# TensorE takes attention steps in pairs: scores of two, values of two, sums of two

### Which function is being tuned?

```python
oa = diff_attention(qa, [ka, cache_a_k], [va, cache_a_v], lam, lam_init, g_subln)   # A: values 128 wide
ob = gqa_attention(qb, [kb, cache_b_k], [vb, cache_b_v])                            # B: values 64 wide
oc = neighbourhood_attention(qc, kc, vc, cache_c_k, cache_c_v, rel_bias)            # C: 2-D window, bias

# in each of them
s = einsum('bqhgd,bkhd->bhgqk', q, k) * scale     # C adds the bias
p = softmax(s)
o = einsum('bhgqk,bkhe->bqhge', p, v)
# A alone: o = rmsnorm(o1 - lam * o2) * (1 - lam_init)
```

### What does the change do?

The loop over steps now advances by two. In each turn TensorE issues the scores of two steps, then the values of the two steps before them, then the sums of those two. `pe_sums` is split from `pe_values`. LAG of A goes from 3 to 2, which also moves the epilogue on ScalarE and VectorE one step forward; the order on those two engines is otherwise as before.

```diff
-LAG = {"A": 3, "B": 2, "C": 2}
+LAG = {"A": 2, "B": 2, "C": 2}
@@ pe_values
                         pe.matmul(ps[64 * x:64 * x + 64, 4 + g % 2, q0:q0 + n], Vt(kt, c, c + 64), p, start=st.first,
                                   stop=stop)
+        def pe_sums(pe, l, mix, ip):
+            st = STEPS[mix][ip]
+            g = st.g
             for kt, q0, n, o in st.parts:
                 for x in range(2):
                     i = pe.matmul(ps[64 * x:64 * x + 64, 6 + g % 2, q0:q0 + n], ones[:, 0:64],
@@ pe_attention
-            for ip in range(n + 8):
-                if ip < n:
-                    pe_scores(pe, l, mix, ip)
-                if 0 <= ip - LAG[mix] < n:
-                    pe_values(pe, l, mix, ip - LAG[mix])
-                if ip - 7 < n and subln_due(mix, ip, 7) is not None:
-                    pe_subln(pe, l, subln_due(mix, ip, 7))
+            for ip in range(0, n + 8, 2):
+                for i in (ip, ip + 1):
+                    if i < n:
+                        pe_scores(pe, l, mix, i)
+                done = [i for i in (ip - 2, ip - 1) if 0 <= i < n]
+                for i in done:
+                    pe_values(pe, l, mix, i)
+                for i in done:
+                    pe_sums(pe, l, mix, i)
+                for i in (ip, ip + 1):
+                    if i - 7 < n and subln_due(mix, i, 7) is not None:
+                        pe_subln(pe, l, subln_due(mix, i, 7))
```

### What does the profiler show before the change?

The page is one execution under the profiler, slowest core; times in us unless marked ns, Lnnn a source line. Parts: engine busy times, 40 slices in busy tenths (PEclk is TensorE's granted clock), DMA queues, the critical chain, the costliest instruction groups (busy, mean ns, idle before and its releaser), DMA issues.

```text
span 4077.1 us, 52520 instructions; the slowest of 8 cores (4047.9 to 4077.1 us)
## 1 busy us (share of the span) xinstructions
PE 3231.3 (79%) x18880; PEld 1327.1 (33%) x18880; DVE 1206.0 (30%) x1802; ACT 1816.1 (45%) x2267; POOL 128.0 (3%) x242
## 2 busy tenths in 40 slices
PE   1776858889877786888987776888997768689897
PEld 1222323334322332334432222333442223234343
DVE  0424113342242311334142412233314240233331
ACT  0566744242256756324136784623304668352320
POOL 0000000000000000000000000000000000000000
PEclk9887989899998898999998888998998888899899
DMA  9302131347510131245731113032863010312342
GB/s 191 86 1 43 20 83 28 72 87 142 93 57 4 40 75 32 47 75 104 145 68 37 19 25 93 14 70 53 141 128 83 1 37 12 97 28 54 68 82 73
DMA packets 64088, 265.86 MB, mean 65 GB/s; under 512 B 8032, under 2 KB 18912, under 8 KB 44896
## 3 DMA queue, kind: packets, MB, share of 16 engines
q0 software_dynamic: 37344, 199.83, 27.5%
q1 hardware_dynamic: 26496, 62.65, 4.4%
HBM read 420.33 MB, written 41.94 MB: 113 GB/s over the span
## 4 chain that ended last, share of the span: by engine, by line
PE 61%; DMA 14%; ACT 10%; DVE 7%; issue 7%; ACTq 0%; DVEq 0%; POOL 0%; SPq 0%; POOLq 0%
PE psall L587 11%; PE psall L574 9%; PE psall L537 7%; PE psall L456 7%; PE psall L488 5%; PE psall L481 5%; PE psall L484 4%; PE psall L416 4%; PE psall L544 4%; ACT pring L707 3%; PE psall L559 3%; DMA wring<-w_gb 3%; DMA rbst<-rbx 2%; DMA wring<-w_mod 2%; DMA wring<-w_ff 2%
## 5 line engine op out<-in xcount | busy, mean ns | idle before, releaser
L707 ACT ACTIVATE pring<-psall,sm_s 128x1024 bf16<-128x1024 f32 x864 | 921.5, 1114 | 225.6 <-PE psall L456 215.9
L574 PE MATMUL psall<-hT_s,wring 128*128 128x512 bf16 x2048 | 464.7, 387 | 48.6 <-ACT hT_s L640 43.1
L456 PE MATMUL psall<-arena 64*128 64x256 bf16 (+1 forms) x2560 | 369.0, 339 | 121.4 <-ACT pring L707 59.1
L587 PE MATMUL psall<-arena,wring 128*128 128x512 bf16 x2048 | 444.6, 379 | 0.9 <-DMA wring<-w_ff 0.6
L537 PE MATMUL psall<-hT_s,wring 128*128 128x512 bf16 x1536 | 380.6, 392 | 51.8 <-DMA wring<-w_gb 51.8
L488 PE MATMUL psall<-pring,ones 128*64 128x256 bf16 (+1 forms) x2560 | 371.3, 340 | 0.0
L623 ACT ACTIVATE sqb<-xT_s 128x1024 bf16<-128x1024 f32 x72 | 71.2, 1046 | 667.8 <-PE psall L380 477.3
L416 PE MATMUL psall<-hT_s,wring 128*128 128x512 bf16 x1344 | 333.8, 398 | 38.4 <-ACT hT_s L640 38.4
L772 ACT ACTIVATE tf<-psall,sm_s 128x512 f32<-128x512 f32 x192 | 131.9, 687 | 434.7 <-PE psall L537 434.6
L481 PE MATMUL psall<-pring,arena 128*128 128x256 bf16 (+1 forms) x896 | 226.0, 361 | 120.0 <-DVE onb L931 66.9
L574 PEld LDWEIGHTS psall<-hT_s,wring 128*128 128x128 bf16 x2048 | 200.9, 99 | 303.1 <-issue 74.3
(11 more groups left out here) (91 smaller groups left out, 2490.2 us busy)
## 6 DMA issues: line engine op xcount, KB each, us to landing
wring<-w_ff POOLq DMA_DIRECT2D x64, 1024.0 KB, 12.9
wring<-w_mod POOLq DMA_DIRECT2D x48, 1024.0 KB, 9.0
wring<-w_gb POOLq DMA_DIRECT2D x48, 768.0 KB, 9.2
wring<-w_qkv POOLq DMA_DIRECT2D x28, 1024.0 KB, 8.7
nkT<-stage SPq DMA_DIRECT2D x36, 512.0 KB, 2.9
nv<-stage SPq DMA_DIRECT2D x64, 256.0 KB, 2.2
rbst<-rbx SPq DMA_DIRECT2D x32, 448.0 KB, 3.4
wring<-w_o POOLq DMA_DIRECT2D x8, 1024.0 KB, 11.4
```

Source lines behind the costliest of these rows:

```text
L456: i = pe.matmul(ps[:, 2 * (ip % 2) + x, o:o + n], KT(0 if mix == "B" else st.j, kt * 128, (kt + 1) * 128)[p, :], QT(st.j, st.qp * 512 + q0 ...
L574: i = pe.matmul(bank(("F", l, j, h)), wv[:, k, jj * 128:(jj + 1) * 128], hT[:, k, h * 512:(h + 1) * 512], start=k == 0, stop=k == 7)
L587: i = pe.matmul(bank(("E", l, c, h)), wv[:, j, :], arena[:, j * 1024 + h * 512:j * 1024 + (h + 1) * 512], start=j == 0, stop=j == 31)
L707: act.activation(out=pring[:, ip % NP, :, :], in_=ps[:, 2 * (ip % 2):2 * (ip % 2) + 2, :], func=AF.Exp, bias=smc("mb", st.col), scale=0.12 ...
```

### How long did it take before?

| quantity | value |
|---|---|
| time, median of 3 runs | 4072.53 us (4072.18 to 4075.15) |
| the profiled execution: its own time, span of its slowest core | 4078.18 us, 4077.1 us |
| spans of the 8 cores | 4047.9 to 4077.1 us |
| mean granted clock of TensorE | 0.907 to 0.917 |
| TensorE busy | 3231.3 us (79%) |
| ScalarE busy | 1816.1 us (45%) |
| VectorE busy | 1206.0 us (30%) |
| share of TensorE in the chain that ended last | 61% |

### Did it help?

Change in run time: +1.2%.

The changed kernel takes 4123.89 us (median; 4114.98 to 4127.16 us in the runs that compare) against 4072.36 us for the kernel before, a ratio of 1.0119 with a 95% interval of 1.0099 to 1.0139. It is slower by 48 us by this ratio and by 51 us by the two medians, where 40 us faster was forecast.

A forecast was written before the change was run, and what follows sets the result against it. TensorE was taken to set the pace in mixer A, and ScalarE in B except at low clock. 48 us gained in A less about 8 lost gave 40 us saved: 4033 us, range 3998 to 4062.

The forecast's parts named there:

- its sum for B and C: Mixers B and C together: nothing net in B; C's 16 us gain against 20 to 25 us back; about 8 us lost.
- Changes between kinds of matmul: TensorE in mixer A: each change costs about 0.11 us; pairs make three fewer, 0.33 us a pair, 1.7 us a unit.
- A gains 48 us: Mixer A: fewer changes save 1.7 us a unit, ScalarE's exponentials take a little back; 1.5 us a unit, 32 units.
- the lag of A: End of an A unit: the shorter lag only moves the score groups issued inside the chain; no gain, no loss.
- A's chain at a unit's end: TensorE waits 4.4 us for VectorE to empty the values bank, then two matmuls take 1.01 us; the same after the change.
- B: nothing net: Mixer B, paced by ScalarE except at low clock: some tenths saved there, cancelled by sums some 0.3 us later.
- The later sums: End of a B unit: ScalarE's epilogue waits for a pair's sums, some 0.3 us later.
- C: 16 us gained, 20 to 25 lost: Mixer C: fewer changes save about 0.1 us a step; seven-step units delay sums 1 to 1.5 us, 16 times.
- The strongest way named to a slower kernel: B and C: TensorE's waits get longer and fewer, clock stays low, 0.3 us a step more; slower had chance 0.09.
- a partial case: B and C: the longer waits and low clock happen only in part; 4090 us.
- the whole: Low clock through most of B and C: 0.3 us a step more over 544 steps outweighs A; some 4150 us.

### Why was the prediction wrong?

The main cause: in mixer B ScalarE sets the pace (in layer 1 of the kernel before it is busy 89.2 of 94.8 us), and in C what it and TensorE wait for each other at a unit's end counts as much as their work. Issuing TensorE's work two steps at a time made ScalarE wait at the end of each unit. The epilogue (ScalarE's two operations on the softmax sums) waits for sums that now come after the values of two steps; the next exponential TensorE needs stands behind that epilogue; TensorE waits over 2.2 us in one piece, drops to half clock, and with two steps of values and sums ahead of the next scores it lets ScalarE wait again. ScalarE's idle time in B rose from 20 to 52 us. B went from 379 to 413 us and C from 397 to 432 over four layers, against a gain of 27 us in A. With the pairs kept and only the epilogue moved one exponential later, the kernel took 4025.6 us, 0.987 of before.

The step of the forecast that failed is its sum for B and C: nothing net and about 8 us lost, where the runs showed 34 and 35 us lost. Point by point:

- Changes between kinds of matmul cost about 0.11 us each, and pairs halve them. Right. TensorE was busy 45 us less. In A at full clock a pair is 0.54 us of scores, 0.97 of values and 0.55 of sums, 2.06 us of work, where two single steps took 2.42. The Trainium skill, "TensorEngine Tiling (Array Packing)", section "Key Properties", says that a change of tiling mode drains the engine. The trace fits: each of these three is 0.11 to 0.12 us longer than its columns need at 2.4 GHz (0.43, 0.85 and 0.43 us), while in B values and sums both use halves of the array's columns, and at half clock four values take 0.85 us to the start of the sums, which is what their columns need at 1.2 GHz.
- A gains 48 us. Right in kind, too large: 27 us. The forecast let ScalarE take back 0.2 us a unit; it took back about half of the 1.7. A pair took 2.22 and 2.44 us from values to values, as the second scores of a turn can wait for an exponential. Every second unit of A holds three more ScalarE operations for the norm of the difference (1.05, 0.67 and 0.58 us). From first values to first values (a layer's first unit left out, mean of six cores) units went from 18.31 to 17.33 us without them and from 19.01 to 18.44 us with them, 0.98 and 0.57 us less where 1.5 was forecast. That the exponentials and these operations set this limit is read from the traces; no run took them away. That the lag of A would matter neither way was right: put back to 3, A took 545 us.
- A's chain at a unit's end stays the same. Right: from the start of the last sums to the next values it took 4.88 us before and 4.88 after (mean of six cores).
- B: nothing net, as some tenths saved at low clock and sums 0.3 us later would cancel. This is the step that failed first. The later sums were seen (0.3 us; measured 0.43, from 0.19 to 0.62 us at one unit's end). What was missed is the second wait: at half clock a turn of two steps puts values and sums of 1.85 us ahead of the next scores, with only two pairs of score banks to run ahead in. ScalarE waited 1.28 us there for 0.57 before. Over all of B the first wait grew by 11 us and the second by 21, where none was forecast.
- C: 16 us gained, 20 to 25 lost (by its own terms, 16 times 1 to 1.5 us, 16 to 24). The mechanism was right and named: units of seven end in the first step of a pair. Its size was not: C lost 35 us net. With the pairs aligned to the units C took 390 us, 7 less than before, so misalignment cost 42 us in 16 units, 2.6 us each, not 1 to 1.5. The forecast counted the late sums and not TensorE's longer wait and the half clock that follow: low-clock time in C went from 83 to 155 us, and back to 81 when aligned.
- The strongest way named to a slower kernel was that TensorE's waits in B and C get longer and fewer and the clock stays low. That is what happened in part. Slower was given a chance of 0.09, with a time of 4090 us for a partial case, 4150 us for the whole; the result is 4124. The forecast's own terms for the whole, 0.3 us in 544 steps against the 48 us gained, add up to 4188 us. Eight unread matmuls in each wait, which keep the clock up with order unchanged, took back 39 of the 69 us lost in B and C. In B they left ScalarE's wait for the late sums as it was (18 us, 6 before) and took the second wait from 34 to 9 us, under the 14 of the kernel before. In C 13 us more of waiting for sums stayed, and how the rest divides between order and the filler's own cost is open. So is how much of the 69 us the clock alone would have made, as the kernel before had 75 us of low clock in B too.

### What carries over to other kernels?

Saving time on an engine pays only in the stages that it bounds: here the same regrouping gained 27 us where TensorE set the pace (A) and lost 69 us in B and C, where ScalarE did or where the two engines' waits for each other decided. When work is issued in groups of two, look for whoever waits for the first of a group and for units whose length the group doesn't divide, and move the waiting operation back: one exponential here changed a kernel at 1.0119 of before into one at 0.9872. Try that move by itself too, for without the groups in B and C it gave 0.9826.

### What did the runs show of the hardware that was not expected?

TensorE's granted clock fell to half after quite short waits. In layer 1 of the changed kernel waits of 2.25 us (B) and 2.41 us (C) at a unit's end were followed by a granted clock of 0.5 (1.2 GHz) for about 3 us; in the kernel before one of 1.57 us in B was too, and one of 1.20 us in C was not. What TensorE did around a wait differs between these places, so the length of the wait alone is not shown to decide. Two waits of 0.83 and 0.61 us, in place of the one of 2.25 us, left the clock full, with B's low-clock time at 25 us instead of 103. Matmuls that nobody reads held it up as well: with eight in each wait, 24 us.
